# The last projection with the prompt's tiles first and the sample last, in four column quarters

## The edit

The sample's tile moves from the first place to the last. The first tile is now a prompt tile. The sample's matmuls take yT and the split weights' two parts as plain FP32: for each of the 16 blocks and both weight parts there are four matmuls, one for each quarter of the 1,024 output columns, and quarter j writes PSUM partitions 32j to 32j + 31. Its residual is loaded, and its result stored, with four DMAs. The scratch tensor yT gets one more tile so that an index of the loop stays inside it.

```diff
+        Q, QN = P // DEC, DM // (P // DEC)
+        is_sample = lambda x: x.fixed and x.t == NT - 1
+        token = lambda x: 0 if is_sample(x) else x.t + 1
+        rows = lambda x: DEC if is_sample(x) else P
...
-                sp.dma_start(yT[x.buf][:, :, 0:x.R], d["yT"][x.t][:, :, 0:x.R]).then_inc(y_in[x.buf], 16)
+                sp.dma_start(yT[x.buf][:, :, 0:rows(x)], d["yT"][token(x)][:, :, 0:rows(x)]).then_inc(y_in[x.buf], 16)
...
+                if is_sample(x):
+                    for j in range(Q):
+                        sp.dma_start(o["y_sample"][0][:, QN * j:QN * j + QN], x1[x.buf][DEC * j:DEC * j + DEC, 0:QN]).then_inc(sum_out[x.buf], 16)
+                else:
+                    sp.dma_start(y[x.t], x1[x.buf][:, :]).then_inc(sum_out[x.buf], 16)
...
             def sums(x):
...
+                if is_sample(x):
+                    dve.wait_ge(s["sum_full"], 2 * x.t + 2)
+                    V.tensor_tensor(x1[x.buf][:, 0:QN], x1[x.buf][:, 0:QN], B_SUM[x.buf][0][:, 0:QN], ALU.add).then_inc(s["sum_made"], 2)
+                    return
...
                 for k in range(K):
-                    if x.sample:
+                    if x.fixed and x.t == 0:
                         pe.wait_ge(s["w_low"], K * n + k + 1)
...
+            def sample(x):
+                pe.wait_ge(s["y_low"], x.t + 1)
+                since(pe, s["sum_made"], x, 2, 2)
+                i = x.buf
+                for k in range(K):
+                    for p, w in enumerate((high, low_half)):
+                        for j in range(Q):
+                            wt = w[QN * j // N][:, k, QN * j % N:QN * j % N + QN].bitcast(F32)
+                            ins = nc.tensor.matmul(B_SUM[i][0][DEC * j:DEC * j + DEC, 0:QN], yT[i][:, k, 0:DEC], wt,
+                                                   start=(k == 0 and p == 0), stop=(k == K - 1 and p == 1))
+                ins.then_inc(s["sum_full"], 2)
...
-            tiles(start, step, both, pe)
+            tiles(start, step, sample, pe)
```

More of the change, by code:

```diff
@@ L166, in program @@
         d["acT"] = nc.dram_tensor("acT", [NT, HC, P], F32).ap()
-        d["yT"] = nc.dram_tensor("yT", [NT, P, DI // P, P], F32).ap()
+        d["yT"] = nc.dram_tensor("yT", [NT + 1, P, DI // P, P], F32).ap()
         for n in "wc_in wx_in wz_in0 wz_in1 x_high x_low".split():
@@ L2322, in load_x @@
                     sp.wait_ge(sum_out[x.buf], 8 * (x.nth2 - 2))
-                sp.dma_start(x1[x.buf][0:x.R, :], d["x1"][x.t][0:x.R, :]).then_inc(x_in[x.buf], 16)
+                if is_sample(x):
+                    for j in range(Q):
+                        sp.dma_start(x1[x.buf][DEC * j:DEC * j + DEC, 0:QN], d["x1"][0][0:DEC, QN * j:QN * j + QN]).then_inc(x_in[x.buf], 16)
+                else:
+                    sp.dma_start(x1[x.buf][:, :], d["x1"][token(x)]).then_inc(x_in[x.buf], 16)
             def store(x):
@@ L2327, in store @@
                 y = o["y_prompt"][0].rearrange("(t r) m -> t r m", r=P)
-                sp.dma_start(o["y_sample"][0] if x.sample else y[x.t - 1], x1[x.buf][0:x.R, :]).then_inc(sum_out[x.buf], 16)
+                if is_sample(x):
+                    for j in range(Q):
+                        sp.dma_start(o["y_sample"][0][:, QN * j:QN * j + QN], x1[x.buf][DEC * j:DEC * j + DEC, 0:QN]).then_inc(sum_out[x.buf], 16)
+                else:
+                    sp.dma_start(y[x.t], x1[x.buf][:, :]).then_inc(sum_out[x.buf], 16)
             def start(x, n):
@@ L2346, in _ @@
             for i in range(2):
-                sp.wait_ge(sum_out[i], 16 * ((NT + 1 - i) // 2))
+                sp.wait_ge(sum_out[i], 16 * ((NT + 1 - i) // 2) + (16 * (Q - 1) if i == (NT - 1) % 2 else 0))
             sp.wait_ge(s["tail_out"], 32)
@@ L2354, in y_high @@
                 since(act, s["sum_full"], x, 2, 2)
-                nc.scalar.activation(yh[x.buf][:, :, 0:x.R], yT[x.buf][:, :, 0:x.R], ACT.Copy).then_inc(s["y_high"], 1)
+                nc.scalar.activation(yh[x.buf][:, :, 0:rows(x)], yT[x.buf][:, :, 0:rows(x)], ACT.Copy).then_inc(s["y_high"], 1)
             def start(x, n):
@@ L2380, in low @@
                 dve.wait_ge(s["y_high"], x.t + 1)
-                V.tensor_tensor(yl[x.buf][:, :, 0:x.R], yT[x.buf][:, :, 0:x.R], yh[x.buf][:, :, 0:x.R].bitcast(F32),
+                V.tensor_tensor(yl[x.buf][:, :, 0:rows(x)], yT[x.buf][:, :, 0:rows(x)], yh[x.buf][:, :, 0:rows(x)].bitcast(F32),
                                 ALU.subtract).then_inc(s["y_low"], 1)
             def sums(x):
-                dve.wait_ge(x_in[x.buf], 8 * x.nth2)
+                dve.wait_ge(x_in[x.buf], 8 * x.nth2 + (16 * (Q - 1) if is_sample(x) else 0))
+                if is_sample(x):
+                    dve.wait_ge(s["sum_full"], 2 * x.t + 2)
+                    V.tensor_tensor(x1[x.buf][:, 0:QN], x1[x.buf][:, 0:QN], B_SUM[x.buf][0][:, 0:QN], ALU.add).then_inc(s["sum_made"], 2)
+                    return
                 for n in range(2):
-                    y = x1[x.buf][0:x.R, N * n:N * n + N]
+                    y = x1[x.buf][:, N * n:N * n + N]
                     dve.wait_ge(s["sum_full"], 2 * x.t + n + 1)
-                    V.tensor_tensor(y, y, B_SUM[x.buf][n][0:x.R, :], ALU.add).then_inc(s["sum_made"], 1)
+                    V.tensor_tensor(y, y, B_SUM[x.buf][n][:, :], ALU.add).then_inc(s["sum_made"], 1)
             def start(x, n):
@@ L2407, in columns @@
             def columns(x, n):
-                i, R = x.buf, x.R
+                i = x.buf
                 since(pe, s["sum_made"], x, 2, 2)
@@ L2411, in columns @@
                 for k in range(K):
-                    if x.sample:
+                    if x.fixed and x.t == 0:
                         pe.wait_ge(s["w_low"], K * n + k + 1)
                     for p, (y, wt) in enumerate(((yh[i], wh), (yh[i], wl), (yl[i], wh))):
-                        ins = nc.tensor.matmul(B_SUM[i][n][0:R, :], y[:, k, 0:R], wt[:, k, :],
+                        ins = nc.tensor.matmul(B_SUM[i][n][:, :], y[:, k, :], wt[:, k, :],
                                                start=(k == 0 and p == 0), stop=(k == K - 1 and p == 2))
                 ins.then_inc(s["sum_full"], 1)
+            def sample(x):
+                pe.wait_ge(s["y_low"], x.t + 1)
+                since(pe, s["sum_made"], x, 2, 2)
+                i = x.buf
+                for k in range(K):
+                    for p, w in enumerate((high, low_half)):
+                        for j in range(Q):
+                            wt = w[QN * j // N][:, k, QN * j % N:QN * j % N + QN].bitcast(F32)
+                            ins = nc.tensor.matmul(B_SUM[i][0][DEC * j:DEC * j + DEC, 0:QN], yT[i][:, k, 0:DEC], wt,
+                                                   start=(k == 0 and p == 0), stop=(k == K - 1 and p == 1))
+                ins.then_inc(s["sum_full"], 2)
             def both(x):
```

## The program it belongs to

```python
D_MODEL = 1024; SEQ = 2048; DEC_SEQ = 32; D_INNER_C = 2048
def c_mixer(x, ...):
    ...
    y = rms_norm(y, g_y...).reshape(B, L, D_INNER_C)
    return x + y.astype(x.dtype) @ w_out, ...     # w_out: (2048, 1024), float32
# called for x_prompt (1, 2048, 1024) and for x_sample (1, 32, 1024)
```

## The kernel as it stood

| | |
|---|---|
| time, median of 3 runs | 2950.64 us (2950.38 to 2951.44) |
| the profiled execution: own time | 2951.54 us |
| the profiled execution: span of its records | 2949.6 us |
| TensorE matmul busy | 2764.1 us, 94% of the span |
| VectorE, ScalarE busy | 59%, 43% |
| share of the chain that ended last, L2415 (the last projection) | 13% of the span |
| load of yT for a prompt tile, 1,024 KB | 5.4 us median from issue to landing |
| granted TensorE clock, mean | 0.965 |

### One profiled run, no edit

The page is one execution under the profiler, slowest core; times in us unless marked ns, Lnnn a source line. Parts: engine busy times, 40 slices in busy tenths (PEclk is TensorE's granted clock), DMA queues, the critical chain, the costliest instruction groups (busy, mean ns, idle before and its releaser), DMA issues. The chain is left out here.

```text
span 2949.6 us, 44785 instructions
## 1 busy us (share of the span) xinstructions
PE 2764.1 (94%) x16290; PEld 2314.7 (78%) x16290; DVE 1732.4 (59%) x4127; ACT 1274.0 (43%) x2617; POOL 45.2 (2%) x165
## 2 busy tenths in 40 slices
PE   6999998799999995899999999899999999699999
PEld 3789897478788874688877888688877888478887
DVE  3344434545555554488887888878887888631111
ACT  4455554444444443245554545445454544420000
POOL 0000000100000000000000000000000000000000
PEclk9899999899999997899999999899999999799999
DMA  5222121423233324533334333433343332232321
GB/s 181 96 91 83 72 88 63 141 91 115 104 112 107 118 105 143 149 101 92 90 107 131 91 91 104 135 101 100 101 122 118 101 100 73 94 117 85 114 85 58
DMA packets 272057, 307.87 MB, mean 104 GB/s; under 512 B 49943, under 2 KB 206106, under 8 KB 269754
## 3 DMA queue, kind: packets, MB, share of 16 engines
q1 hardware_dynamic: 269938, 300.73, 32.0%
q10 hardware_dynamic: 1992, 5.48, 0.5%
HBM read 221.85 MB, written 84.30 MB: 104 GB/s over the span
## 5 line engine op out<-in xcount | busy, mean ns | idle before, releaser
L2196 PE MATMUL bank<-h_high,region 128*128 128x256 f32 (+1 forms) x3072 | 591.9, 293 | 8.7 <-DMA h_low<-h1T_low_d 8.5
L2196 PEld LDWEIGHTS bank<-h_high,region 128*128 128x128 f32 x3072 | 489.8, 191 | 47.0 <-issue 29.9
L2196 PE MATMUL bank<-h_low,region 128*128 128x256 f32 (+1 forms) x1536 | 437.6, 285 | 0.0
L2196 PEld LDWEIGHTS bank<-h_low,region 128*128 128x128 f32 x1536 | 292.7, 191 | 0.0
L2016 DVE SCALAR_TENSOR_TENSOR conv_acc<-u,convw,conv_acc 128x256 f32<-128x256 f32 (+1 forms) x576 | 247.1, 484 | 25.7 <-ACT conv_acc L1898 23.4
L2187 PE MATMUL bank<-wz_high,h_high 128*128 128x512 f32 (+1 forms) x544 | 224.8, 413 | 5.4 <-DVE region L2112 4.6
L2415 PE MATMUL bank<-region,yT_high 128*128 128x512 f32 (+1 forms) x544 | 213.0, 391 | 4.2 <-DVE yT_low L2381 4.2
L2187 PE MATMUL bank<-wz_high,h_low 128*128 128x512 f32 (+1 forms) x544 | 216.8, 398 | 0.0
L2187 PE MATMUL bank<-region,h_high 128*128 128x512 f32 (+1 forms) x544 | 216.6, 398 | 0.0
L738 PE MATMUL bank<-region,hT_high 128*128 128x512 f32 (+5 forms) x544 | 190.1, 349 | 12.1 <-DVE wa_low L595 12.1
L738 PE MATMUL bank<-wa_low,hT_high 128*128 128x512 f32 (+5 forms) x544 | 187.1, 344 | 0.0
(11 more groups left out here) (297 smaller groups left out, 5979.3 us busy)
## 6 DMA issues: line engine op xcount, KB each, us to landing
h_high<-h1T_high_d SPq DMA_DIRECT2D x64, 512.0 KB, 5.9
h_low<-h1T_low_d SPq DMA_DIRECT2D x64, 512.0 KB, 6.7
acb<-acT SPq DMA_DIRECT2D x64, 512.0 KB, 4.0
yT<-yT_t SPq DMA_DIRECT2D x64, 256.0 KB, 3.6
yT_in<-yT SPq DMA_DIRECT2D x16, 1024.0 KB, 5.4
xin<-in_x_prompt SPq DMA_DIRECT2D x16, 512.0 KB, 3.6
h0T_high_d<-hT_high SPq DMA_DIRECT2D x16, 512.0 KB, 2.6
h0T_low_d<-hT_low SPq DMA_DIRECT2D x16, 512.0 KB, 3.5
```

The source lines that it names most:

```text
L2196: ins = M(out, wt[:, k, col:col + P], y[h.par][:, k, h.h0:h.h0 + h.n], start=(k == 0 and p == 0), stop=(k == KT - 1 and p == 2))
```

## A guess before measuring

The prediction took TensorE as the limit where the change acts: 2950.6 - 21.95 (tile removed) + 4.9 (later start) + 19 (sample) = 2952.5 us, the end about even. It predicted 2952 us, range 2945 to 2977 us.

## On the chip

The edit hardly moved the run time (-0.16%).

The kernel takes 2944.03 us (median of 13 runs) with the change and 2949.16 us (13 runs) without it: the ratio is 0.9984, 95% interval 0.9976 to 0.9992. By the ratio that is 4.7 us less, 2.4 to 7.1 us by the interval. Two of the 13 runs with the change were slow, 5492.64 and 3484.63 us, which none of the kernel before's runs was; the ratio leaves them out (the median of the other 11 is 2943.30 us), and no trace shows their cause. It is small: 0.16%.

The account below looks back on a forecast made before the run.

Parts of the forecast that it names:

- the sample's term: Last projection's end: the sample's 128 FP32 matmuls of 256 columns, mostly overlapping in four quarters, add 19 us.
- both ends: Limits for the sample's matmuls: 14 us with four quarters truly side by side, 57 us one after another.
- One tile less: Last projection on TensorE: one of 17 equally costly tiles leaves the path, removing 21.95 us.
- The low clock and the splitting of the weights: Start of the last projection: both stay in the path, since a prompt tile now pays them.
- A later start: Ahead of the first matmul: the four times larger first tile's load, rounding and subtraction add 4.9 us.
- The end: After the last matmul: last addition of 256 columns instead of 512, four stores for one, about even.
- The rival that quarters would run one after another: Sample's matmuls: no overlap, 57 us, kernel about 2990 us; chance of slower by over 0.2% was 0.38.
- the forecast's own best case: Last projection: perfect overlap of the quarters and a start costing only 3 us, giving 2946 us.

## Review

### Why the forecast was wrong

The forecast was 2952.5 us by its sum, close to the time before. Measured were 2944.03 us, and a ratio of 0.9984 to the kernel before.

**The main cause of the outcome.** The change took one tile's 22.6 us off TensorE and put the sample's projection of 13.99 us in its place. It is that short because four matmuls that write four different groups of 32 partitions run at the same time at full rate each. With the same matmuls sent to one group of partitions the sample took 55.38 us and the kernel 2983.82 us (one run). With two groups it took 27.77 us. That gain of 8.6 us is more than the 4.4 us that the larger first tile costs at the start; with 0.4 us at the end the stage is 4.6 us shorter. Both halves of the change are needed as they stand. With the prompt tiles first and the sample last but computed as before, the stage was 3.3 us longer. With the sample first and computed in quarters, it was 3.1 us longer (an estimated 1.3 us of that with a later issue of the weights' load) and the kernel slower (ratio 1.0016, interval 1.0004 to 1.0028).

**The step that failed: the sample's term.** It was put at 19 us, the 14 us of four matmuls perfectly side by side and a loss to the 256 weight loads. It measured 13.99 us: there was no loss. The FP32 rate behind both ends, 0.448 us for a matmul of 256 columns, was about right: with all matmuls in one group of partitions it is 55.38 / 128 = 0.433 us. The weight loads hide behind the matmuls even there, since a record steps by 0.216 us, less than the 0.224 us scaled up from FP32 matmuls elsewhere in the kernel. The loss that was added had no row behind it. It alone is 5 us, and 5 us was more than the whole effect. The forecast also said that the tile's gain is spent half on the start and half on FP32. Its own terms say otherwise, 4.9 us and 19 us against 21.95 us; measured were 4.4 us and 14.0 us against 22.6 us.

The Trainium skill's page "TensorEngine Tiling (Array Packing)" gives up to 4x for a dimension of at most 32 (Overview, Theoretical Speedup). The runs agree: 55.38 / 13.99 = 3.96.

**One tile less: right.** 21.95 us was forecast for the tile that leaves TensorE's path; the FP32R matmuls became 22.6 us shorter. The small rest goes with the slow phase at the start, which was shorter in this execution: where 16 prompt tiles ran wholly at the full clock, behind the sample in quarters, they took 348.40 us, or 21.8 us each. The low clock and the splitting of the weights passed to the first prompt tile, as forecast. The windows of the kernel after (busy time and records of PE, granted clock, DMA share, GB/s):

```profile
2571.00:2576.00 5.00, 0.24 (x1) 0.50 1.04 401
2576.00:2581.00 5.00, 5.00 (x14) 0.58 1.04 387
2581.00:2586.00 5.00, 5.00 (x24) 1.00 1.04 412
```

The granted clock is 0.50, the level of 1.2 GHz, while TensorE has next to nothing to do, and 1.00, 2.4 GHz, from 2581 us on. From the first matmul to the first one with a short step to the next it is 2580.45 - 2575.76 = 4.7 us; before, it was 2577.10 - 2571.28 = 5.8 us. That difference belongs to these two executions and was not tested further.

The Trainium skill's page "TensorE: Matmul & The Clock Gate" says that the default state is throttled and that activity releases it (Part 1, What's actually happening). The windows agree: after more than 8 us without matmuls the clock is still low, and it rises once they run.

**A later start: right in kind, a little too large.** 4.9 us was forecast for the larger first tile ahead of the first matmul, 4.4 us measured. The load takes 4.91 us, not the 5.4 us of the other loads of this size; the rounding and the subtraction are as forecast. With the move alone, the sample computed as before, it was the same 4.4 us.

**The end: forecast even, and even as far as can be seen.** From the last matmul to the end of the span it is 4.8 us for 5.2. One addition of 256 columns takes 0.42 us for 0.69, and four stores of 32 KB do about as well as one of 512 KB. But a kernel with the same last stores as before had an end of 4.4 us, so 0.4 us is within what this stretch varies by.

**The rival that quarters would run one after another: wrong for this order of the stream, nearly right for another.** The forecast priced it at 57 us for the sample. With the quarters in four separate passes the sample took 52.88 us and the kernel 2983.14 us (one run). The forecast saw both ends, 14 and 57 us, and went wrong in treating a value between them as likelier than the lower one.

**The baseline.** The forecast started from 2950.64 us, the median of three runs. The median of all 13 is 2949.16 us, so 1.5 us of the distance between forecast and result is the starting point's. With the measured terms the sum is 2949.16 - 22.6 + 4.4 + 14.0 - 0.4 = 2944.6 us. The range's lower end of 2945 us left only 1 us below the forecast's own best case of 2946 us. Two later sets of 13 runs of the kernel before had medians of 2945.82 and 2948.34 us, so medians of different sets can differ by nearly as much as the effect, and each ratio here is taken within one set.

### What to carry to other kernels

Matmuls with 32 output rows cost TensorE as much as those with 128: in the kernel before, one of 512 columns steps by 0.23 us in either case (2595.86 to 2596.09 us in the sample's tile, 2596.09 to 2596.32 us in the next). Spread over four groups of 32 PSUM partitions, with neighbours in the stream going to different groups, four run in the time of one, and here that paid even though FP32 takes two records for each matmul. FP32R in quarters was not tried. Put such a piece where TensorE is the limit and all its operands are there: at the start of a stage that still waits for weights the same saving turned into a wait. Count what the tile that takes the freed first place costs before the first matmul.

### What the runs showed of the hardware

- Up to four groups of 32 output partitions are independent in FP32 with all 128 rows in use: 55.38, 27.77 and 13.99 us for the same 256 records in one, two and four groups.
- Overlap comes from neighbours in the stream, with a short reach. The same matmuls into four groups took 13.99 us with the groups in turn and 52.88 us in four separate passes. In separate passes the last four records of one quarter ran beside the first four of the next, at each of the three changes. So a matmul started ahead of one that stands before it and goes to another group: by the records 0.42 us ahead (2949.33 and 2949.75 us).
- Where all matmuls went to one group, the weight loads of 32 columns added nothing that can be seen: a record stepped by 55.38 / 256 = 0.216 us.
- The start of the last stage differed by up to 5 us between executions (2562.3 and 2567.3 us) with the same work ahead of it. An effect of 4 us is seen far better in the stage's own length than in one time. The stretch behind the last matmul varied too, 4.4 and 5.2 us with the same last stores.
